# A transformer block on one core: opening the second projection inside the gated embedding that precedes it

## The chip, the cores and the metric

One core of a Trainium2 chip runs one program. Its engines are TensorE (PE; PEld its weight loads), VectorE (DVE), ScalarE (ACT), GpSimd (POOL) and SyncE (SP, here a queue of DMAs); ACT and POOL also issue DMAs. The metric is device time in microseconds, the median of several runs.

## What is computed

Two blocks in a row over 1024 tokens of 1024 numbers. The first block ends with a mixture of experts and a gated per-layer embedding; the second begins with a norm and a projection:

```python
    x = x + hierarchical_moe(...)
    ple_gate = jax.nn.sigmoid(rms_norm(x, norm_ple[l]) @ w_ple_gate[l])
    x = x + ple_gate * (p[l] @ w_ple_proj[l])
# second block
    h = rms_norm_2(x, pre_norm_w[l])
    proj = h @ w_in[l]
```

All in 32-bit floats. Each product is made of three TensorE passes: both operands are split into a rounded high part (ScalarE or GpSimd) and the rest (VectorE or GpSimd), and high x high, high x low, low x high are added up.

## The kernel before

`build_program` runs phases one after the other. Between two phases all engines meet in a barrier and the phase's semaphores are cleared. The change touches the phase `moe_ple` and its successor, the second call of `norm_project` (named pin2).

**End of `moe_ple`, the embedding.** Eight tiles of 128 rows (t = 0 to 7). For a tile, SP loads the rows (L4413) and GpSimd gathers the experts' outputs; VectorE adds them (L4797), ScalarE squares (L4558), VectorE scales by the inverse root (L4812), TensorE transposes (`turn`), VectorE multiplies by the gain (`copy`, L4818), ScalarE rounds (L4565), VectorE takes the rest (L4821). TensorE forms the gate in two halves of 512 columns (`gate_half`, 24 matmuls each), ScalarE takes the sigmoid of each (L4586), VectorE multiplies it by the embedding's product and adds the rows (`finish`, L4844 and L4846), and SP stores the tile into the scratch tensor `x3` (L4417). Every engine has one program order: TensorE does gate half 0 of tile t, turn of t+1, gate half 1; VectorE does copy(t+1), norm(t+2), finish(t); ScalarE does gate half 0, rounding of t+1, gate half 1, square of t+2. SP waits at the end for every store to land (L4441).

**Start of `norm_project`.** After the barrier SP and ACT load half weight blocks (L242, L243), rows of tiles 0 and 1, the identity and the norm weights (L307 to L310); the other tiles and the next weight block follow (L250, L256). TensorE turns the norm weights (L422) and each tile (L429), VectorE multiplies by the gain (`gain_rows`, L369), ScalarE rounds (L314), VectorE takes the rest (`rest`, L373). The first weight block is rounded by ScalarE in two halves (L325, L327) and split by VectorE (L379). Then a tile is multiplied with the block: 24 matmuls (L437). There are 16 column blocks of 353; the second block is rounded and split by GpSimd in one piece each (L292, a drain, L294), and the second block's product waits for that. GpSimd itself issues ten small loads for a later mixer once the last row tile is in, ahead of that split (L2672 to L2677). From the second block on the blocks alternate between two buffers, and results leave through ScalarE (L345) and VectorE (L408).

```python
                pool.tensor_copy(wt[b][0][:, :, :], raw[b][:, :, :])
                pool.drain()
                pool.tensor_tensor(wt[b][1][:, :, :], raw[b][:, :, :], wt[b][0][:, :, :].bitcast(F32), ALU.subtract)\
                    .then_inc(split, 1)
```

## Time and profile before

| what | us |
|---|---|
| median of 3 runs (lowest, highest) | 3122.59 (3118.99, 3128.85) |
| the profiled execution | 3126.39 |
| its span in the trace | 3124.6 |
| TensorE busy in the span | 2866.2 (92%) |
| VectorE, ScalarE, GpSimd busy | 1896.0, 1266.8, 836.4 |
| embedding: first weighing of rows to last addition | 1834.1 to 1957.6 |
| second projection: first instruction, first product | 1961.6, 1976.2 |

Times in the trace count from the span's start. A busy share averages over stages with different limits, so the seam is read from its own rows. The granted clock of TensorE is a share of full speed: 1.00 is 2.4 GHz, 0.50 is 1.2 GHz.

### The profile page before, as it was taken

The page shows a single profiled execution, that of the slowest core. Times are in us where ns is not written, and L with a number is a line of the kernel's source. Part 1 is how long each engine was busy: PE and PEld are TensorE (multiplying, and loading weights), DVE is VectorE, ACT ScalarE, POOL GpSimd, SP SyncE. Part 2 cuts the span into 40 slices and gives each one's busy share as a digit, 9 for nine tenths or more (in the row PEclk, how much of TensorE's full clock was granted, in tenths as well). Part 3 has the DMA queues.
Part 4 walks back from the last instruction along what each step waited for, and adds up shares of the span by engine and source line. Part 5 has one row for each costly group of instructions (what it writes and reads, how often), then busy time and mean ns, then how long its engine had stood idle before and what let it go on. Part 6 is the DMA issues. An engine that isn't in the chain of part 4 may idle for free. (4 is left out here: it accounts for less than half of the span.)

```text
span 3124.6 us, 52543 instructions
## 1 busy us (share of the span) xinstructions
PE 2866.2 (92%) x21080; PEld 2480.9 (79%) x21080; DVE 1896.0 (61%) x2350; ACT 1266.8 (41%) x1819; POOL 836.4 (27%) x602
## 2 busy tenths in 40 slices
PE   7999999888898994999999989799999997967898
PEld 7999997777665883788888867699999965756687
DVE  4365665776566546889899855400467587686412
ACT  3000004555356422788787744311111275443311
POOL 4222312343124102222222110377232152232200
PEclk9999999989899996999999999899999998987999
DMA  5456332111334434999999853636576552232321
GB/s 180 160 194 237 128 120 96 53 33 41 109 122 145 157 122 191 371 402 404 397 400 394 341 204 108 159 130 199 193 229 206 185 193 98 95 107 68 128 71 51
DMA packets 195324, 564.28 MB, mean 181 GB/s; under 512 B 26080, under 2 KB 99680, under 8 KB 168944
## 3 DMA queue, kind: packets, MB, share of 16 engines
q1 hardware_dynamic: 149744, 466.10, 41.5%
q10 hardware_dynamic: 34624, 64.17, 5.6%
q0 software_dynamic: 10752, 31.13, 3.2%
q8 instruction: 148, 2.42, 0.3%
q14 instruction: 56, 0.46, 0.0%
HBM read 442.14 MB, written 126.40 MB: 182 GB/s over the span
## 5 line engine op out<-in xcount | busy, mean ns | idle before, releaser
L437 PE MATMUL pin_psum<-pin_sb_w,pin_sb_hT 128*128 128x354 f32 (+1 forms) x5376 | 981.8, 345 | 15.4 <-DVE pin_sb_hT L373 5.8
L437 PEld LDWEIGHTS pin_psum<-pin_sb_w,pin_sb_hT 128*128 128x128 f32 x5376 | 939.2, 190 | 53.9 <-issue 8.1
L4741 DVE TENSOR_TENSOR moe_sb_wlo<-moe_sb_raw,moe_sb_whi 128x2048 fp32r<-128x2048 f32 x192 | 434.0, 2287 | 71.4 <-ACT moe_sb_whi L4490 71.4
L4490 ACT ACTIVATE moe_sb_whi<-moe_sb_raw 128x2048 fp32r<-128x2048 f32 x192 | 365.2, 1916 | 105.4 <-PE moe_psum L4896 79.7
L345 ACT ACTIVATE pin_sb_xt<-pin_psum,pin_sb_ss 128x353 f32<-128x353 f32 (+1 forms) x112 | 63.4, 587 | 507.6 <-PE pin_psum L437 433.5
L408 DVE TENSOR_SCALAR pin_sb_xt<-pin_psum,pin_sb_ss 128x353 f32<-128x353 f32 (+1 forms) x112 | 69.0, 625 | 293.7 <-PE pin_psum L437 293.5
L4896 PE MATMUL moe_psum<-moe_sb_whi,moe_sb_xhi 128*128 128x512 f32 x512 | 205.3, 401 | 8.4 <-DVE moe_sb_xlo L4745 8.4
L292 POOL CAST pin_sb_w<-pin_sb_raw 128x2832 fp32r<-128x2832 f32 (+1 forms) x26 | 74.5, 2864 | 487.7 <-PE pin_psum L437 464.6
L4896 PE MATMUL moe_psum<-moe_sb_whi,moe_sb_xlo 128*128 128x512 f32 x512 | 202.0, 394 | 0.0
L4896 PE MATMUL moe_psum<-moe_sb_wlo,moe_sb_xhi 128*128 128x512 f32 x512 | 201.6, 394 | 0.0
L294 POOL TENSOR_TENSOR pin_sb_w<-pin_sb_raw,pin_sb_w 128x2832 fp32r<-128x2832 f32 (+1 forms) x26 | 186.4, 7169 | 23.3 <-issue 20.4
L4454 POOL COPY moe_sb_idx<-moe_sb_idx_all 128x1 int32 x30 | 24.6, 819 | 370.2 <-PE moe_psum L4885 370.2
L4896 PEld LDWEIGHTS moe_psum<-moe_sb_whi,moe_sb_xhi 128*128 128x128 f32 x512 | 97.6, 191 | 28.4 <-DVE moe_sb_xlo L4745 5.5
L4896 PEld LDWEIGHTS moe_psum<-moe_sb_whi,moe_sb_xlo 128*128 128x128 f32 x512 | 97.3, 190 | 21.1
L4896 PEld LDWEIGHTS moe_psum<-moe_sb_wlo,moe_sb_xhi 128*128 128x128 f32 x512 | 97.8, 191 | 19.6
L4896 PE MATMUL moe_psum<-moe_sb_whi,moe_sb_ahi 128*128 128x512 f32 x256 | 103.6, 405 | 2.0 <-DVE moe_sb_alo L4749 2.0
L4199 PE MATMUL pin_psum<-states_sb_w_hi,states_sb_mhi 128*128 128x512 f32 x256 | 101.0, 394 | 0.0
L4896 PE MATMUL moe_psum<-moe_sb_whi,moe_sb_alo 128*128 128x512 f32 x256 | 100.9, 394 | 0.0
L4896 PE MATMUL moe_psum<-moe_sb_wlo,moe_sb_ahi 128*128 128x512 f32 x256 | 100.4, 392 | 0.0
L4199 PE MATMUL pin_psum<-states_sb_w_lo,states_sb_mhi 128*128 128x512 f32 x256 | 100.2, 392 | 0.0
L4199 PE MATMUL pin_psum<-states_sb_w_hi,states_sb_mlo 128*128 128x512 f32 x256 | 100.2, 391 | 0.0
L4456 POOL DMA_INDIRECT moe_sb_xb<-scratch_hbuf,moe_sb_idx x30 | 90.2, 3006 | 34.3 <-issue 34.3
(738 smaller groups left out, 5691.6 us busy)
## 6 DMA issues: line engine op xcount, KB each, us to landing
moe_sb_raw<-in_w_gate SPq DMA_DIRECT2D x64, 1024.0 KB, 6.9
moe_sb_raw<-in_w_up SPq DMA_DIRECT2D x64, 1024.0 KB, 7.9
moe_sb_raw<-in_w_down SPq DMA_DIRECT2D x64, 1024.0 KB, 7.4
scratch_proj<-pin_sb_xt ACTq DMA_DIRECT2D x16, 1412.0 KB, 8.7
scratch_proj<-pin_sb_xt ACTq DMA_DIRECT2D x12, 1792.0 KB, 7.0
pin_sb_raw<-in_w_in SPq DMA_DIRECT2D x15, 1412.0 KB, 9.2
pin_sb_raw<-in_w_in SPq DMA_DIRECT2D x11, 1792.0 KB, 8.8
scratch_ybuf<-moe_sb_yb ACTq DMA_DIRECT2D x32, 512.0 KB, 8.4
```

What stands on the lines that cost most here:

```text
L292: pool.tensor_copy(wt[b][0][:, :, :], raw[b][:, :, :])
L294: pool.tensor_tensor(wt[b][1][:, :, :], raw[b][:, :, :], wt[b][0][:, :, :].bitcast(F32), ALU.subtract)\
L345: a.activation(og[b][:, t, :], ps[:, t, 0:width], ACT.Copy, scale=ss[:, 3, t:t + 1]).then_inc(act_free, 1)
L408: v.tensor_scalar(og[b][:, t, :], ps[:, t, 0:width], ss[:, 3, t:t + 1], None, ALU.mult).then_inc(dve_free, 1)
L437: mm = te.matmul(ps[:, t, 0:cols], hT[a_part][:, k, t * P:(t + 1) * P], wt[b][w_part][:, k, :], start=(k == 0 and n == 0), stop=(k == KD - ...
L4199: mm = te.matmul(ps[:, sum_bank(t) + h, :], m[t % 2][:, k, :], v[k][:, h * 512:(h + 1) * 512], start=(k == 0 and i == 0), stop=(k == KM - ...
L4454: pool.tensor_copy(idx[b][:, :], idx_all[:, bass.ds(n, 1)])
L4456: pool.indirect_dma_start(out=xb[b][:, :], out_offset=None, in_=hbuf, in_offset=bass.IndirectOffsetOnAxis(ap=idx[b][:, :].bitcast(U32), ax ...
L4490: s.activation(whi[q][:, :, :], raw[q][:, :, :], ACT.Copy).then_inc(hi, 1)
L4741: tt(wlo[q][:, :, :], raw[q][:, :, :], whi[q][:, :, :].bitcast(F32), ALU.subtract).then_inc(lo, 1)
L4896: mm = te.matmul(out, xp[:, k, :], wp[q][:, w_at, :], start=(first and i == 0), stop=(last and i == 2))
```

## The change

`moe_ple` gets an object `Ahead` that places seven of the next phase's tiles at the addresses that they have there (identity, gain, the rows, the first turned tile, raw, high and low part of the first weight block; the low part lies over the raw). Into these it does the following work during its last tiles.

- SP issues the weight block (after the store of tile 2), identity and gain (after that of tile 4), and reads the finished rows of tiles 0 to 6 back from `x3` (after the stores of tiles 4, 5 and 6), each after its own store has landed. The last store is no longer waited for in this phase; the next one does so before it loads tile 7.
- GpSimd sets the padding column to zero, ScalarE rounds the block in two halves after tiles 4 and 5, VectorE splits it in two halves after tiles 5 and 6.
- TensorE turns the next phase's tile 0 between the two gate halves of tile 7; VectorE multiplies it by the gain; tile 7 is finished in two halves of 512 columns.
- `norm_project` increments the semaphores of what is done, and starts with the rounding of tile 0. Its other weight blocks use the loads as before, tile 7 is loaded ahead of them.
- In the second projection GpSimd's rounding and split of the second block are cut into eight parts of 354 columns.
- The embedding's own weights are placed elsewhere, their low parts partly over the raw ones, so that ScalarE no longer waits for the last split before it moves products out (L4579).

```diff
+class Ahead:
+    TILES = NT - 1
+    def __init__(self, nc, base, places, width, gain, w, stored):
+        self.base, self.width, self.gain, self.w, self.stored = base, width, gain, w, stored
+        cols = width + width % 2
+        at = lambda n, shape, place, dt=F32: nc.alloc_sbuf_tensor_at(f"ahead_{n}", shape, dt, offset=base + 4 * places[place])
+        self.ident, self.gcol, self.xt, self.hg = at("ident", [P, P], "ident"), at("gcol", [P, KD], "gcol"), at("xt", [P, NT, D], "xt"), at("hg", [P, KD, P], "hg0")
+        self.raw, self.hi, self.lo = at("raw", [P, KD, cols], "w01"), at("hi", [P, KD, cols], "w00", F32R), at("lo", [P, KD, cols], "w01", F32R)
...
@@ norm_project, SP @@
+            if ahead:
+                for done in (ident_in, gain_in, first_in, w_in[0], *x_in[0:ahead.TILES]):
+                    sp.sem_inc(done, 16)
...
+                    if ahead:
+                        sp.wait_ge(ahead.stored, 16)
...
-                    for t in range(2, NT):
+                    for t in range(ahead.TILES if ahead else 2, NT):
                         sp.dma_start(xt[:, t, :], x[t * P:(t + 1) * P, :]).then_inc(x_in[t], 16)
@@ norm_project, GpSimd @@
-                pool.tensor_copy(wt[b][0][:, :, :], raw[b][:, :, :])
+                n_parts = KD if ahead and opening(c) else 1
+                parts = [slice(i * KD // n_parts, (i + 1) * KD // n_parts) for i in range(n_parts)]
+                for ks in parts:
+                    pool.tensor_copy(wt[b][0][:, ks, :], raw[b][:, ks, :])
                 pool.drain()
-                pool.tensor_tensor(wt[b][1][:, :, :], raw[b][:, :, :], wt[b][0][:, :, :].bitcast(F32), ALU.subtract)\
-                    .then_inc(split, 1)
+                for ks in parts:
+                    ins = pool.tensor_tensor(wt[b][1][:, ks, :], raw[b][:, ks, :], wt[b][0][:, ks, :].bitcast(F32), ALU.subtract)
+                ins.then_inc(split, 1)
@@ norm_project, VectorE (ScalarE and TensorE likewise for theirs) @@
+            if ahead:
+                v.sem_inc(gained, 1)
+                v.sem_inc(first_split, 1)
+                v.sem_inc(split, 1)
...
-            gain_rows(0)
+            if not ahead:
+                gain_rows(0)
             rest(0)
-            rest_of_first(0, first_split)
+            if not ahead:
+                rest_of_first(0, first_split)
@@ moe_ple, SP @@
+            def load_next(t):
+                sp.wait_ge(l_y_st[t % AHEAD], 16 * (t // AHEAD) + 16)
+                sp.dma_start(n_xt[:, t, :], out[t * P:(t + 1) * P, :]).then_inc(n_x_in if t else n_first_in, 16)
...
+                if t == 2:
+                    sp.dma_start(n_raw[:, :, 0:ahead.width], ahead.w.rearrange("(k p) n -> p k n", p=P)[:, :, 0:ahead.width]).then_inc(n_w_in, 16)
+                if t == 4:
+                    sp.dma_start(n_ident[:, :], g["ident"]).then_inc(n_const_in, 16)
+                    sp.dma_start(n_gcol[:, :], ahead.gain.rearrange("(k p) -> p k", p=P), allow_slow_non_contiguous=True).then_inc(n_const_in, 16)
+                for next_t in {4: (0, 1), 5: (2, 3, 4), 6: (5, 6)}.get(t, ()):
+                    load_next(next_t)
...
-                sp.wait_ge(l_y_st[b], 16 * NT // AHEAD)
+                sp.wait_ge(l_y_st[b], 16 * (NT // AHEAD) - (16 if b == (NT - 1) % AHEAD else 0))
+            sp.wait_ge(n_x_in, 16 * (ahead.TILES - 1))
@@ moe_ple, GpSimd, at its end @@
+            pool.wait_ge(added.sem, added.done(2))
+            pool.memset(n_raw[:, :, ahead.width:], 0.0).then_inc(n_padded, 1)
@@ moe_ple, ScalarE, after norm(t + 2) @@
+                if t in (4, 5):
+                    ks = slice(KD // 2 * (t - 4), KD // 2 * (t - 3))
+                    s.wait_ge(n_w_in, 16)
+                    s.wait_ge(n_padded, 1)
+                    s.activation(n_hi[:, ks, :], n_raw[:, ks, :], ACT.Copy).then_inc(n_high, 1)
...
-                if j >= 2:
-                    s.wait_ge(w_lo, KW)
@@ moe_ple, VectorE @@
-                finish(t)
+                if t < NT - 1:
+                    finish(t)
+                if t in (5, 6):
+                    rest_of_next(t - 5)
+            ve.wait_ge(p_sums, P_ORDER.index(NT - 1) + 1)
+            finish_half(NT - 1, 0)
+            gain_next()
+            finish_half(NT - 1, 1).then_inc(added.sem, 1)
@@ moe_ple, TensorE @@
+            def turn_next():
+                te.wait_ge(n_const_in, 32)
+                te.wait_ge(n_first_in, 16)
+                te.wait_ge(added.sem, added.done(NT - 2))
+                for k in range(KD):
+                    mm = te.transpose(block_of(ps, 6, k), n_xt[:, 0, k * P:(k + 1) * P], n_ident[:, :])
+                mm.then_inc(n_turned, 1)
...
                     gate_half(t, 0)
                     if t + 1 < NT:
                         turn(t + 1)
+                    else:
+                        turn_next()
                     gate_half(t, 1)
```

The new functions of VectorE: `rest_of_next` is one subtraction over half the block (as L379), `gain_next` one multiplication of the turned tile by the gain (as L369), `finish_half` the two lines of `finish` over 512 columns, each half behind its own sigmoid.

## Rows read from the trace of the kernel before

**Rows 1.** Chain that ended last, 1962 to 2208 us: start, length, what

```profile
1962.58 5.88 DMA pin_sb_junk<-in_pre_norm_w
...
1974.39 1.65 DVE pin_sb_w L379
...
1976.17 5.45 PE pin_psum L437 x24
1981.63 0.87 PE pin_psum L429 x8
1982.50 3.90 PE pin_psum L437 x24
...
2015.10 193.11 PE pin_psum L437 x1176
```

**Rows 2.** Windows: length, busy us of each engine, granted clock, DMA

```profile
1840.30:1844.10 3.80, 0.21 (x2) 0.00 (x0) 2.43 (x2) 1.06 (x1) 0.00 (x0) 0.80 0.55 174
1844.10:1849.00 4.90, 4.82 (x11) 3.81 (x12) 3.10 (x6) 1.35 (x3) 1.50 (x2) 0.50 0.05 8
...
1961.60:1976.20 14.60, 4.11 (x18) 3.37 (x18) 4.42 (x5) 3.60 (x3) 2.04 (x6) 0.50 0.87 309
...
1976.20:1979.10 2.90, 2.90 (x10) 2.90 (x11) 2.90 (x3) 1.82 (x2) 0.00 (x0) 0.50 1.01 410
...
2020.00:2420.00 400.00, 397.88 (x2437) 397.60 (x2436) 152.43 (x219) 49.62 (x83) 193.06 (x157) 1.00 0.58 189
```

**Rows 3.** Timeline of ScalarE, then VectorE, tiles 6 and 7 of the embedding

```profile
1939.04 1.28 ACT L4586 ACT_TABLE_LOAD   x1 [3.82 <-DVE moe_sb_xt L4846]
...
1940.83 1.05 ACT L4565 ACTIVATE moe_sb_hThi<-moe_sb_hT 128x1024 fp32r<-128x1024 f32 x1
...
1954.40 0.60 ACT L4586 ACTIVATE moe_sb_l_sg<-moe_psum 128x512 f32<-128x512 f32 x1 [4.84 <-PE moe_psum L4979]
...
1939.06 1.23 DVE L4818 TENSOR_TENSOR moe_sb_hT<-moe_psum,moe_sb_gcol 128x1024 f32<-128x1024 f32 x1
...
1955.09 1.22 DVE L4844 TENSOR_TENSOR moe_sb_l_sg<-moe_sb_l_sg,moe_psum 128x1024 f32<-128x1024 f32 x1 [8.96 <-ACT moe_sb_l_sg L4586]
1956.39 1.23 DVE L4846 TENSOR_TENSOR moe_sb_xt<-moe_sb_xt,moe_sb_l_sg 128x1024 f32<-128x1024 f32 x1
```

**Rows 4.** Timeline of SP's queue at the seam; landings of a tile's store and load

```profile
1957.64 0.32 SPq L4417 DMA_DIRECT2D scratch_x<-moe_sb_xt  x1
1961.59 0.38 SPq L242 DMA_DIRECT2D pin_sb_raw<-in_w_in  x1
...
scratch_x<-moe_sb_xt SPq DMA_DIRECT2D x1, 512.0 KB, 2.6
...
moe_sb_xt<-scratch_x SPq DMA_DIRECT2D x4, 512.0 KB, 4.0
```

**Rows 5.** Timelines of TensorE, VectorE, GpSimd in the first block; landing of a GpSimd load

```profile
2007.71 4.18 PE L437 MATMUL pin_psum<-pin_sb_w,pin_sb_hT 128*128 128x354 f32 x24 [1.32 <-DVE pin_sb_hg L369]
...
2008.78 6.26 DVE L373 TENSOR_TENSOR pin_sb_hT<-pin_sb_hg,pin_sb_hT 128x1024 fp32r<-128x1024 f32 x1 [1.13 <-ACT pin_sb_hT L314]
...
1980.42 0.87 POOL L2672 DMA_DIRECT2D pin_sb_s_prm<-in_s_lambda_re  x1 [16.48 <-DMA pin_sb_xt<-scratch_x]
...
1986.48 1.16 POOL L2677 DMA_DIRECT2D pin_sb_s_bc<-in_s_b_im  x1
...
2007.71 6.25 POOL L294 TENSOR_TENSOR pin_sb_w<-pin_sb_raw,pin_sb_w 128x2832 fp32r<-128x2832 f32 x1 [17.39 <-issue]
...
pin_sb_s_bc<-in_s_b_im POOLq DMA_DIRECT2D x1, 128.0 KB, 20.8
```

**Rows 6.** Timelines of VectorE and GpSimd in the first projection

```profile
40.24 1.72 DVE L373 TENSOR_TENSOR pin_sb_hT<-pin_sb_hg,pin_sb_hT 128x1024 fp32r<-128x1024 f32 x1 [1.12 <-ACT pin_sb_hT L314]
...
40.85 2.27 POOL L546 TENSOR_TENSOR pin_sb_rg<-pin_sb_rope,pin_sb_gains 128x512 f32<-128x512 f32 x1
```

**Rows 7.** Groups by line and shape, VectorE: busy us, mean ns

```profile
L4749 DVE TENSOR_TENSOR moe_sb_alo<-moe_psum,moe_sb_ahi 128x512 fp32r<-128x512 f32 x2 | 1.4, 688 | 0.7 <-ACT moe_sb_ahi L4502 0.7
```

More of the change, by code:

```diff
@@ L167, in block_of, with norm_project @@
     return ps[:, b + j // 4, (j % 4) * P:(j % 4 + 1) * P]
-def norm_project(nc, name, x, gain, w, width, out, pad_rows, ident_d, aside=None, follow=None):
+class Ahead:
[6 more added lines that the diff above has]
+        self.raw, self.hi, self.lo = at("raw", [P, KD, cols], "w01"), at("hi", [P, KD, cols], "w00", F32R), at("lo", [P, KD, cols], "w01", F32R)
+def norm_project(nc, name, x, gain, w, width, out, pad_rows, ident_d, aside=None, follow=None, ahead=None):
     HK = KD // 2
@@ L179, in norm_project @@
     with Phase(nc, name, follow.PLACES if follow else None, follow.WORDS if follow else 0) as ph:
-        ident = ph.sb("ident", [P, P])
-        gcol = ph.sb("gcol", [P, KD])
-        xt = ph.sb("xt", [P, NT, D])
-        hg = [ph.sb(f"hg{b}", [P, KD, P]) for b in range(2)]
+        ident = ahead.ident if ahead else ph.sb("ident", [P, P])
+        gcol = ahead.gcol if ahead else ph.sb("gcol", [P, KD])
+        xt = ahead.xt if ahead else ph.sb("xt", [P, NT, D])
+        hg = [ahead.hg if ahead and b == 0 else ph.sb(f"hg{b}", [P, KD, P]) for b in range(2)]
         junk = ph.sb("junk", [P, D])
@@ L188, in norm_project @@
         raw = [ph.sb(f"raw{b}", [P, KD, cols]) for b in range(2)]
-        wt = [[ph.sb(f"w{b}{part}", [P, KD, cols], F32R) for part in range(2)] for b in range(2)]
+        wt = [[ahead.hi, ahead.lo] if ahead and b == 0 else [ph.sb(f"w{b}{part}", [P, KD, cols], F32R) for part in range(2)] for b in range(2)]
         og = [xt[:, :, 512 * b:512 * b + width] for b in range(2)]
@@ L362, in _ @@
         def _(v):
-            v.wait_ge(gain_turned, 1)
-            v.tensor_copy(gcol[:, :], ps[:, 5, 0:KD])
-            v.drain()
+            if ahead:
+                v.sem_inc(gained, 1)
+                v.sem_inc(first_split, 1)
+                v.sem_inc(split, 1)
+            else:
+                v.wait_ge(gain_turned, 1)
+                v.tensor_copy(gcol[:, :], ps[:, 5, 0:KD])
+                v.drain()
             def gain_rows(t):
@@ L379, in rest_of_first @@
                 v.tensor_tensor(wt[0][1][:, ks, :], raw[0][:, ks, :], wt[0][0][:, ks, :].bitcast(F32), ALU.subtract).then_inc(sem, 1)
-            gain_rows(0)
+            if not ahead:
+                gain_rows(0)
             rest(0)
-            rest_of_first(0, first_split)
+            if not ahead:
+                rest_of_first(0, first_split)
             gain_rows(1)
-            rest_of_first(1, split)
+            if not ahead:
+                rest_of_first(1, split)
             for t in range(2, NT):
@@ L421, in _ @@
             te.wait_ge(gain_in, 16)
-            te.transpose(ps[:, 5, 0:KD], g8, ident[0:KD, 0:KD]).then_inc(gain_turned, 1)
+            if ahead:
+                te.sem_inc(gain_turned, 1)
+                te.sem_inc(turned, 1)
+            else:
+                te.transpose(ps[:, 5, 0:KD], g8, ident[0:KD, 0:KD]).then_inc(gain_turned, 1)
             def turn(t):
@@ L443, in multiply @@
                 if isinstance(c, int) and c == 0:
-                    turn(0)
+                    if not ahead:
+                        turn(0)
                     for t in range(NT):
@@ L4261, in token_marks, with moe_ple @@
     return np.concatenate([row, block, tile, np.arange(P, dtype=np.float32)[:, None]], axis=1).astype(np.float32)
-def moe_ple(nc, L, cst, hbuf, ybuf, x, p, out, g):
+def moe_ple(nc, L, cst, hbuf, ybuf, x, p, out, g, ahead):
     KW, NR, AHEAD = KD + 2, 4, 4
@@ L5006, in body @@
                         turn(t + 1)
+                    else:
+                        turn_next()
                     gate_half(t, 1)
```

73 lines of the change are left out of this document (51 added, 22 removed).

## The prediction, made before the changed kernel ran

> **What bounds the kernel now.** I read the chain of waits first, for the seam between the embedding phase and the second projection, then the windows over it (TensorE's busy time and granted clock), then the timelines of the engines that hand over there. In the chain the reader is to see that from 1961.5 us, when all engines leave the barrier, the end is set for 7 us by loads (the last is the 4 KB of norm weights, 5.88 us), then by the turn, gain, rounding and splitting of weights and rows in series, and that the first product starts only at 1976.17 [rows 1]. In the windows TensorE has 4.11 us of work in 14.6 us there, at the lower of its two clock levels (0.50, 1.2 GHz) [rows 2]. Before that lies the end of the embedding: the last sigmoid at 1954.40, two full-width VectorE passes to 1957.62 [rows 3], the store, its landing, the barrier [rows 4]. At the end of the first block, VectorE's split of the last rows takes 6.26 us, where a pass of that width takes 1.23 [rows 3], beside a 6.25 us GpSimd subtraction, and TensorE resumes only when it ends, 2015.10 [rows 1, 5]. Behind that TensorE is busy 397.88 of 400 us at full clock [rows 2]: what is gained ahead of 2015 is kept.
>
> **The change, part by part.**
>
> *In the embedding's loop.* ScalarE's two roundings of half a weight block stand behind tiles 4 and 5, where ScalarE next waits 3.82 us; a 1024-wide rounding takes 1.05, so these, 1416 wide, some 1.4 [rows 3]: nothing. Their waits hold up the sigmoid behind them only if the weights are late; those are issued two tiles earlier, after tile 2's store. VectorE's half splits cost 1.65 us each [rows 1]. The first stands behind finish(5), just ahead of the gain of tile 7 that VectorE takes up at 1939.06, so that moves to 1940.70 and ends at 1941.93; ScalarE's rounding there starts at 1940.83 today, held 0.5 us by the sigmoid, so it moves only to 1941.95, and TensorE's last tile by **+1.1** [rows 3]. The second stands behind finish(6), in front of an idle of 8.96 us [rows 3]: nothing. GpSimd's padding is last in its queue: nothing. TensorE's turn of the next phase's first tile, between the two halves of the last gate product, has its operands long before (issued behind tile 4's store, three tiles before): **+0.87** [rows 1], and the second half stands behind it. The wait that the new placement of tiles drops (ScalarE's for the last weight split) stands ahead of the loop's first tile, which waits for gathered rows all the same: nothing, or a little gained. SP's loads of finished rows wait at most for a store's 2.6 us landing [rows 4]; behind them is only the next store, a half product later.
>
> *The end of the phase.* Last sigmoid 1954.40+1.1+0.87=1956.4. Then 0.69 us to VectorE's start as now, and half a multiply and half an addition instead of whole ones. A 512-wide VectorE pass with a PSUM operand takes 0.69 us, a 1024-wide one 1.22 [rows 3, 7], the gap between two 0.08: 0.69x2+0.08=1.46, done at 1958.55, **0.93 later** than today. Store issue 0.34. Today the next phase's first instruction comes 1.35 us after the store has landed (1957.64+2.6=1960.24, then 1961.59 [rows 4]); the landing is no longer waited for, so 1958.9+1.35=1960.2: **-1.4**. If the barrier needs the 1.35 after the landing only in part, -2.0; if something else there still waits for it, +0.9.
>
> *The start of the projection.* One ScalarE rounding (1.05), one VectorE split (1.23 [rows 3]) and hand-overs of 0.2 lead to the first product: 1960.2+2.5=1962.7, not 1976.17. SP's eleven semaphore increments have no row; each costs between nothing and what a DMA issue on SP takes (0.32 [rows 4]), so the sixth, which frees the second tile's turn, comes after 0 to 1.9 us, and with the turn (0.87, twice that at the lower clock) TensorE is free at 0.9 to 3.6: hidden, or +1.1; I take hidden, since an increment moves no data. The first product took 5.45 us, low clock for 2.9 us of it; a steady one 3.90 [rows 1, 2]. TensorE now pauses some 4 us, and the trace has such a pause: 3.8 us with hardly a matmul, and then 4.9 us at 0.50 [rows 2]. With 0.34 us a matmul at that level (8.6 of the 24 in 2.9 us) that is 14.4 matmuls, and the other 9.6 take 1.56: 6.5. I take 6.0, between these two; 3.9 if the clock holds, 8.2 if it stays low throughout. 1962.7+6.0, then the turn 0.87, gives 1969.5 for the second product, not 1982.50: **-13.0** in all so far. The remaining six tiles keep their pitch.
>
> *The end of the first block.* Without the GpSimd subtraction VectorE's split of the last rows would end at 2008.78+1.23=2010.0, ahead of the product before (2007.71+3.90=2011.6), so TensorE would go on at 2011.6: **-3.5**. The subtraction is now in eight parts, 354 wide: 0.78 us each by 6.25/8, at most 1.57 by a 512-wide one that itself had to wait (2.27x354/512 [rows 6]). I take 0.85. VectorE then waits for one part at most, and even the upper end fits into the 1.6 us that it has. That it gets in between is what the first projection shows: amid GpSimd's back-to-back subtractions a split took only 1.72 us, and the 512-wide one that began 0.6 us after it was drawn out to 2.27 [rows 6]. Eight parts of rounding are hidden: GpSimd stands still for 17.39 us behind its rounding. That standstill ends when its own ten loads have landed (1986.48+20.8=2007.3, next instruction 2007.71), 27.3 us after the first of them went out [rows 5]. They go out when the last row tile has landed. Now SP issues that at 1961.5, behind the store; a tile of rows lands in 4.0 us [rows 4], so the loads start at 1965.5, have landed by 1992.8, and the parts, with two passes of VectorE between them, end by 2001.5. The second block opens at 2002.5 (2015.10+3.90-16.5). Nothing lost, by a thin 1 us; were the tile to take twice that, the parts would end 3 us late.
>
> **Sum:** +1.1+0.87-1.1 (halves) -2.3 (landing) -11.6 (start) -3.5 = **-16.5**. The profiled execution took 3126.4 us, 1.8 outside the span: 3109.9. It is 3.8 above the median of the runs shown (3122.6), so in those terms **3106.1**.
>
> **Rivals.**
> *The stall stays* (0.16). VectorE waits behind all eight parts, or the parts end late and the second block waits. For it: 1 us of room. Against: the case of taking turns [rows 6]. The gain is 13.0, the time 3109.6. The Trainium skill, SBUF — State Buffer, SBUF: two separate sides, says that whichever of the two engines starts first holds the shared ports for the whole instruction and the other is blocked fully; it does not say who is next when one of many short ones ends, so by it alone this rival is as likely as the forecast. The trace agrees on the whole instruction: VectorE's split ended 1.08 us after GpSimd's end (2015.04, 2013.96 [rows 5]).
>
> *The loop pays* (0.12). The second half of the embedding now moves 5 MB more (a weight block of 1412 KB and seven tiles of 512). If tiles 6 and 7 came 4 us late each, their landing (4.0) doubled, the loop would lose 8: 16.5-8=8.5 gained, 3114. Against: these rows are issued ahead of the new loads in the same queue.
>
> *Not what it says* (0.04). The barrier waits for the last store's landing after all: 2.3 less, 3108.4.
>
> *Slower* (0.04). GpSimd's ten small loads now run beside two weight blocks issued together and the last rows. The second block needs the eighth part by 2002.5; from 2019.0 on the kernel is slower than before. With the last of those loads issued at 1971.5 (6 us after the first, as now) and 9 us for the parts, that takes a landing of 38.5 us in place of 20.8. At three times today's, 62.4, the parts would start at 2034 and end at 2043: 24 slower, 3147. Against: the same loads stood behind the same two blocks before, and they start 15 us earlier now.
>
> **Numbers.** The forecast (all of it within its bounds) has 0.64. Its own range: from -19 (clock holds, shorter barrier) to -13 (low clock throughout, late increments), 3103.5 to 3109.5. With the spread of the median of the three runs (3119 to 3129) and the rivals on the weak side: 3100 to 3114. 0.3% is 9.4 us, about what a measurement of this kernel can tell from no change. Faster by more: nearly all of the forecast, 0.14 of the stall, the late store, a little of the loop: 0.82. Same: the rest of these, 0.14. Slower: 0.04.
>
> **What would show it.** Right: the barrier left at about 1960.2, first product within 3 us of it, at 0.50 first; second product near 1969.5; VectorE's last split of rows under 2.2 us; TensorE without a wait between last product of block one and block two; the gain of tile 7 some 1.6 us later than today. Wrong: last gate product more than 3 us later than 1954.4; a first projection product later than 1965; TensorE waiting on GpSimd's eighth part.

## The result, and the profile after

The changed kernel takes 3101.23 us (median of 8 runs, 3096.36 to 3106.44), the kernel before beside it 3119.64 (8 runs, 3111.77 to 3128.85): a ratio of 0.9932, interval 0.9915 to 0.9949, or 21.2 us gained (15.9 to 26.5); the two medians differ by 18.4. Run once more beside other kernels it gave 0.9928 (0.9909 to 0.9947). The forecast was 3106.1 and a gain of 16.5: right in direction and in most of its steps, too small in the sum. 3101.23 lies in the range of 3100 to 3114; by the ratio, taken from the median of 3119.64, it is 3098.4, 1.6 below the low end.

The profiled execution took 3096.36 us, span 3094.2. Comparisons below are of intervals, not of times from the start. An interval that serves throughout: from the first load of the down weights (1772.05 before, 1771.76 after) to the **opening**, the first product of the projection's second block (2020.63 and 2001.70). It was 248.58 us and is 229.94: 18.6 less.

The prediction put the opening of the kernel before at 2019.0, the end of the last wait plus a product of 3.90. The trace has that product at 5.53 us, at a mean granted clock of 0.69. TensorE in the kernel before, then the window of that product there and in e_before_again, the same kernel executed once more, where the clock held (columns as in [rows 2]):

```profile
2015.10 6.17 PE L437 MATMUL pin_psum<-pin_sb_w,pin_sb_hT 128*128 128x354 f32 x27 [3.21 <-DVE pin_sb_hT L373]
```

```profile
2015.09:2020.62 5.53, 5.52 (x24) 5.53 (x25) 1.80 (x5) 3.60 (x7) 1.98 (x9) 0.69 0.79 263
2015.08:2019.09 4.01, 4.00 (x24) 4.00 (x25) 1.81 (x5) 3.60 (x7) 0.94 (x5) 1.00 1.00 326
```

In this document the opening is the start of the second block's first product, read from each trace. The expectations below were written with it some 4 us after the start of the product before it, which is too early where the clock fell: 64.6 and 69.9 there are 66.2 and 72.7 here.

The loop and the end of the embedding, VectorE's timeline of the changed kernel from the finish of tile 5 on, against [rows 3]:

```profile
1936.59 1.63 DVE L4928 TENSOR_TENSOR ahead_lo<-ahead_raw,ahead_hi 128x1416 fp32r<-128x1416 f32 x1
1938.29 1.23 DVE L4887 TENSOR_TENSOR moe_sb_hT<-moe_psum,moe_sb_gcol 128x1024 f32<-128x1024 f32 x1
...
1949.74 1.22 DVE L4933 TENSOR_TENSOR ahead_hg<-moe_psum,ahead_gcol 128x1024 f32<-128x1024 f32 x1
1954.69 0.69 DVE L4921 TENSOR_TENSOR moe_sb_l_sg<-moe_sb_l_sg,moe_psum 128x512 f32<-128x512 f32 x1 [3.73 <-ACT moe_sb_l_sg L4650]
1955.45 0.69 DVE L4923 TENSOR_TENSOR moe_sb_xt<-moe_sb_xt,moe_sb_l_sg 128x512 f32<-128x512 f32 x1
```

The half split (L4928) stands ahead of tile 7's gain (L4887), as reckoned, and the last pass ends 2.1 us after the last sigmoid (1954.06; before 3.2). From the store of tile 0 to that sigmoid the loop takes 85.04 us in place of 82.84.

SP's queue and TensorE across the seam, against [rows 4] and [rows 1]:

```profile
1956.17 0.32 SPq L4469 DMA_DIRECT2D scratch_x<-moe_sb_xt  x1
1959.14 0.32 SPq L274 DMA_DIRECT2D ahead_xt<-scratch_x  x1
```

```profile
1958.52 1.94 PE L473 MATMUL pin_psum<-ahead_ident,ahead_xt 128*128 128x128 f32 x8 [4.50 <-SPq L261]
1960.48 0.66 PE L481 MATMUL pin_psum<-ahead_hi,pin_sb_hT 128*128 128x354 f32 x1
...
1976.96 0.43 PE L481 MATMUL pin_psum<-ahead_hi,pin_sb_hT 128*128 128x354 f32 x1 [1.33 <-DVE pin_sb_hT L410]
...
1992.88 0.43 PE L481 MATMUL pin_psum<-ahead_hi,pin_sb_hT 128*128 128x354 f32 x1 [1.32 <-DVE pin_sb_hg L406]
2001.70 2.53 PE L481 MATMUL pin_psum<-pin_sb_w,pin_sb_hT 128*128 128x354 f32 x14 [0.72 <-POOL pin_sb_w L322]
```

The next phase's first instruction starts at 1958.03, 1.86 us after the last store's issue (3.95 before), and the first product 2.45 us after that, where it had taken 14.6. The second turn is the 1.94 us in front of it: its eight passes at the lower clock level just cover rounding and split of tile 0. Two waits are new, 1.33 us in the middle of the block and 0.72 us for GpSimd at the opening; the 3.21 us in front of the last product, and with them its low clock, are gone.

Windows (columns as in [rows 2]) over the pause, the first product's start, its rest, and 400 us from the opening:

```profile
1953.90:1958.50 4.60, 0.12 (x1) 0.01 (x1) 1.38 (x2) 0.99 (x2) 0.45 (x3) 0.98 0.28 114
1958.50:1962.00 3.50, 3.46 (x14) 3.09 (x15) 2.45 (x2) 0.90 (x2) 1.58 (x3) 0.54 0.57 158
1962.00:1965.00 3.00, 3.00 (x20) 3.00 (x19) 1.23 (x1) 1.97 (x3) 0.00 (x0) 1.00 1.03 363
2001.70:2401.70 400.00, 397.88 (x2445) 397.59 (x2446) 154.15 (x220) 51.16 (x87) 194.66 (x164) 1.00 0.60 196
```

After 4.6 us of pause the clock is near 0.50 (1.2 GHz) for 3.5 us, more than half of which is the turn, so the first product took 4.57 us, not 6.0. Now the chain that ended last:

```profile
1959.14 4.35 DMA ahead_xt<-scratch_x
1963.49 2.39 issue
1965.88 1.69 POOL pin_sb_s_prm L2717 x2
...
1973.32 4.35 POOL pin_sb_w L319 x8
1977.68 15.72 issue
1993.40 7.36 POOL pin_sb_w L322 x7
2000.76 0.90 POOLq L2732
...
2001.70 28.33 PE pin_psum L481 x173
```

Before, this stretch of the chain was loads, VectorE and TensorE [rows 1]; now it is GpSimd from end to end: loads, rounding, a standstill that ends 0.5 us after the last of its ten loads has landed (1992.93), subtraction. That is what the experiments had to weigh.

### The profile page after: what moved, and what is told of

Its sections match the earlier page's. It is cut to its first block and busy times, and to the rows that moved or that the text cites. A ratio compares the mean times of both kernels' runs of the same rounds, so it can differ in the third digit from the quotient of the medians.

```text
span 3094.2 us, 52569 instructions
## 1 busy us (share of the span) xinstructions
PE 2856.1 (92%) x21079; PEld 2468.4 (80%) x21079; DVE 1900.8 (61%) x2351; ACT 1267.3 (41%) x1819; POOL 839.2 (27%) x617
## 5 line engine op out<-in xcount | busy, mean ns | idle before, releaser
L481 PE MATMUL pin_psum<-pin_sb_w,pin_sb_hT 128*128 128x448 f32 (+1 forms) x3840 | 724.8, 350 | 9.8 <-DVE pin_sb_hT L410 2.8
L481 PEld LDWEIGHTS pin_psum<-pin_sb_w,pin_sb_hT 128*128 128x128 f32 x3840 | 682.5, 189 | 48.6 <-issue 5.6
L481 PE MATMUL pin_psum<-ahead_hi,pin_sb_hT 128*128 128x354 f32 x1024 | 253.2, 326 | 2.7 <-DVE pin_sb_hT L410 1.3
L481 PEld LDWEIGHTS pin_psum<-ahead_hi,pin_sb_hT 128*128 128x128 f32 x1024 | 180.4, 188 | 3.5 <-DVE pin_sb_hT L410 2.0
L377 ACT ACTIVATE pin_sb_xt<-pin_psum,pin_sb_ss 128x448 f32<-128x448 f32 x48 | 29.8, 635 | 357.0 <-PE pin_psum L481 285.0
L481 PE MATMUL pin_psum<-ahead_lo,pin_sb_hT 128*128 128x354 f32 x512 | 166.5, 325 | 0.0
L319 POOL CAST pin_sb_w<-pin_sb_raw 128x3584 fp32r<-128x3584 f32 (+2 forms) x26 | 58.1, 2259 | 395.4 <-PE pin_psum L481 372.1
L448 DVE TENSOR_SCALAR ahead_xt<-pin_psum,pin_sb_ss 128x353 f32<-128x353 f32 x64 | 36.7, 583 | 192.5 <-PE pin_psum L481 192.4
L322 POOL TENSOR_TENSOR pin_sb_w<-pin_sb_raw,pin_sb_w 128x3584 fp32r<-128x3584 f32 (+2 forms) x26 | 144.2, 5557 | 19.0 <-issue 16.9
L4990 PEld LDWEIGHTS moe_psum<-moe_sb_whi,moe_sb_xlo 128*128 128x128 f32 x512 | 97.3, 190 | 21.3
L4990 PEld LDWEIGHTS moe_psum<-moe_sb_wlo,moe_sb_xhi 128*128 128x128 f32 x512 | 97.7, 191 | 19.7
```

The costliest lines, as they stand in the source:

```text
L319: pool.tensor_copy(wt[b][0][:, ks, :], raw[b][:, ks, :])
L322: ins = pool.tensor_tensor(wt[b][1][:, ks, :], raw[b][:, ks, :], wt[b][0][:, ks, :].bitcast(F32), ALU.subtract)
L448: v.tensor_scalar(og[b][:, t, :], ps[:, t, 0:width], ss[:, 3, t:t + 1], None, ALU.mult).then_inc(dve_free, 1)
L481: mm = te.matmul(ps[:, t, 0:cols], hT[a_part][:, k, t * P:(t + 1) * P], wt[b][w_part][:, k, :], start=(k == 0 and n == 0), stop=(k == KD - ...
L4990: mm = te.matmul(out, xp[:, k, :], wp[q][:, w_at, :], start=(first and i == 0), stop=(last and i == 2))
```

## The experiments

Five stretches were read in each execution: the start to the first load of the down weights; from there to the store of tile 0; on to the last sigmoid; on to the opening; on to the projection's last product (and, not shown, the rest). In us:

| kernel | start | to store 0 | to sigmoid | to opening | to last product |
|---|---|---|---|---|---|
| before | 1772.1 | 99.5 | 82.8 | 66.2 | 481.3 |
| e_before_again | 1771.4 | 97.8 | 84.0 | 65.9 | 477.0 |
| e_before_3 | 1769.2 | 98.3 | 82.8 | 66.9 | 477.2 |
| e_before_4 | 1765.9 | 99.1 | 82.8 | 63.2 | 481.4 |
| e_before_placed | 1772.2 | 98.1 | 82.8 | 72.7 | 477.9 |
| e_before_parts | 1767.2 | 100.0 | 84.0 | 62.4 | 478.7 |
| e_before_parts_2 | 1770.3 | 97.7 | 82.8 | 62.6 | 480.9 |
| after | 1771.8 | 97.3 | 85.0 | 47.6 | 476.2 |
| e_after_again | 1776.4 | 97.9 | 85.2 | 46.8 | 478.0 |
| e_wait_back | 1766.5 | 99.4 | 84.7 | 47.3 | 477.4 |
| e_one_piece | 1761.6 | 97.9 | 85.0 | 51.1 | 476.7 |
| e_store_waited | 1764.0 | 97.8 | 85.1 | 48.0 | 476.2 |
| e_whole_finish | 1765.1 | 98.2 | 85.3 | 47.8 | 475.7 |
| e_split_after | 1772.0 | 98.1 | 84.1 | 48.1 | 477.2 |
| e_turn_after | 1771.2 | 99.6 | 84.1 | 51.1 | 477.1 |
| e_rows_after | 1761.2 | 97.9 | 85.1 | 51.7 | 479.8 |
| e_paced | 1768.0 | 97.8 | 84.1 | 46.3 | 475.9 |
| e_zeros_late | 1776.6 | 97.8 | 84.4 | 46.3 | 478.3 |

The reader sees first what chance does: the start, the same instructions in all, spreads over 15 us. Only differences that go with the edit count. The kernels from "after" on start the projection early, the seven above do not. A **collision** below is a split of rows by VectorE that is drawn out, or made to wait, while GpSimd rounds or splits the second block.

**The wait that was dropped.** e_wait_back restores it in the changed kernel, e_before_placed drops it (with the new placement) in the kernel before.

```diff
             def keep_p(j):
                 s.wait_ge(p_sums, j + 1)
+                if j >= 2:
+                    s.wait_ge(w_lo, KW)
```

> ScalarE waits again for the last weight split before it moves products 2 to 5 out. Read: from the first expert's last output product being under way (load of the down weights, 1789.5) to the store of tile 0. It took 81.8 us before the change and 79.6 after. Theory A, the dropped wait is worth those 2.3 us, which the forecast put at nothing or a little: 81.5 to 82.0 here, and the seam (store of tile 5 to first product of the second block, 65.0) unchanged within 0.3. Rival B, the 2.3 us are chance (DMA arrivals, TensorE's clock in the two executions): 79.3 to 80.3 here.

> The kernel before with one part of the change alone: the embedding's weights placed elsewhere and ScalarE's wait for the last split dropped. Read: from the first issue of the down weights to the store of tile 0, 99.5 us before, 97.3 to 98.1 in the four kernels without that wait, 99.4 with it. Theory A, the dropped wait alone does that: 97.3 to 98.2 here, and from the last sigmoid to the second block's opening 64.6 as before. Rival B, it needs something else of the change (other loads, other queues): 99.2 to 99.7. Beside it, from that opening to the end of the span: 1105.6 before, 1092.5 to 1104.3 in the five kernels with the change. If that is spread between executions, any value there can come; if the change makes it, 1105 or more.

99.4 (81.7 in the terms of the first text) and 98.1: as theory A had it in both, though e_before_placed missed its other half, an unchanged way to the opening (see below). But the kernel before run again gave 97.8 with the wait, and e_turn_after 99.6 without. Over all, 98.8 with it (7 executions) and 98.0 without (11), each over more than 2 us: on average it is worth some 0.8 us, and the 2.3 of the first pair were mostly chance.

**Eight parts or one.** e_one_piece undoes them in the changed kernel; e_before_parts has them alone.

```diff
-                n_parts = KD if ahead and opening(c) else 1
+                n_parts = 1
```

> GpSimd rounds and splits the second block in one piece each again, everything else as changed. Theory A, the eight parts are what removes the stall: VectorE's last split of rows takes over 6 us again (1.47 with parts), TensorE waits some 3 us for it, and the second block opens 3.1 us later (68.1 us after the store of tile 5 in place of 65.0). Rival B, with the new phases the two no longer meet or the second block is held by GpSimd alone: the split under 2.2 us and 65.0 to 65.5. Beside it: VectorE's split of tile 3, drawn out to 3.66 us by the eight rounding parts, stays drawn out beside one piece of 2.6 us (3.0 to 3.7).

VectorE's splits of tiles 3 and 7 and GpSimd's two pieces in e_one_piece:

```profile
1963.80 3.42 DVE L410 TENSOR_TENSOR pin_sb_hT<-pin_sb_hg,pin_sb_hT 128x1024 fp32r<-128x1024 f32 x1 [1.13 <-ACT pin_sb_hT L343]
...
1984.27 5.78 DVE L410 TENSOR_TENSOR pin_sb_hT<-pin_sb_hg,pin_sb_hT 128x1024 fp32r<-128x1024 f32 x1 [1.13 <-ACT pin_sb_hT L343]
...
1963.49 2.64 POOL L319 CAST pin_sb_w<-pin_sb_raw 128x2832 fp32r<-128x2832 f32 x1
1982.71 6.26 POOL L322 TENSOR_TENSOR pin_sb_w<-pin_sb_raw,pin_sb_w 128x2832 fp32r<-128x2832 f32 x1 [16.58 <-issue]
```

Theory A: the split is 5.78 us again (1.47 in parts), TensorE waits 2.73, the product behind that wait takes 5.46 us at a mean clock of 0.70, and the opening comes at 51.1 (68.4 after the store of tile 5). The split of tile 3 is drawn out by one rounding piece (3.42) as by eight (3.66): that collision comes from where the rounding falls, not from the parts.

> The kernel before with one part of the change alone: GpSimd rounds and splits the second block in eight parts. Theory A, the parts take the subtraction's stall away and cap what the rounding costs: no split of rows over 3.8 us, and 60.5 to 63 us from the last sigmoid to the opening (64.6 and 69.9 in one piece); in time 3 to 8 us below the kernel before (ratio 0.9974 to 0.9990). Rival B, what the parts give is taken back by GpSimd itself, which ends later in parts: 64 or more, ratio above 0.9995.

> The kernel before with GpSimd's work in eight parts, once more: 62.3 from the last sigmoid to the opening in its first execution. Theory A, the parts cap every collision, so it stays within 61.8 to 63.5 wherever the chain falls. Rival B, it varies as the kernel in one piece does: 61.8 to 67.

62.4 and 62.6, longest splits 1.72 and 1.47: theory A, twice. In time the parts alone measured 0.9976 (0.9963 to 0.9988), 7.5 us, where the seam shows 3.0 (65.6 is the mean of four executions of the kernel before). Both profiled executions (3115.95, 3122.41) were slower than that kernel's median of 12, 3110.56; what the others saved is not in these traces and stays open.

**What holds the opening.** Three edits undo one thing each that the change does ahead of the barrier.

e_store_waited (SP at the end of the embedding):

```diff
             sp.wait_ge(n_x_in, 16 * (ahead.TILES - 1))
+            sp.wait_ge(ahead.stored, 16)
```

e_split_after (the block is loaded ahead, but rounded by ScalarE and split by VectorE in the projection):

```diff
-                    s.activation(n_hi[:, ks, :], n_raw[:, ks, :], ACT.Copy).then_inc(n_high, 1)
...
-                if t in (5, 6):
-                    rest_of_next(t - 5)
...
+                    a.activation(wt[0][0][:, ks, :], ahead.raw[:, ks, :], ACT.Copy).then_inc(first_high, 1)
...
+            rest_of_first(0, first_split)
             gain_rows(1)
+            rest_of_first(1, split)
```

e_whole_finish:

```diff
-            finish_half(NT - 1, 0)
             gain_next()
-            finish_half(NT - 1, 1).then_inc(added.sem, 1)
+            finish(NT - 1)
```

> The embedding phase waits for its last store to land, as before the change. Theory A, the landing stood on the path in full but for the part that overlapped: from the issue of that store to the next phase's first instruction 3.9 us (1.86 without the wait), the second block opens 2.0 us later (67.0 after the store of tile 5). Rival B, the barrier's own work hides the landing: 1.9 to 2.4 and 65.0 to 65.5.

> The weight block is loaded ahead, but rounded and split in the projection, as before the change. Theory A, the loads are the larger part of what the early start brings: the loop gains 1.0 back (no half split ahead of tile 7's gain), the first product starts some 4.3 us after the barrier (2.4 with the splitting done) and waits in its middle for the second half, and the second block opens 67 to 68.5 us after the store of tile 5 (65.0), 2 to 3.5 us of the 15. Rival B, rounding and splitting are the larger part: 71 us or more.

> The last tile is finished in one piece again, the gain of the next phase's tile 0 ahead of it. Theory, and no rival gives another value: from the last sigmoid's start to the issue of the last store 3.2 us (2.1 in halves), and since GpSimd's chain starts with that store, the opening of the second block 1.1 us later too (48.5 to 48.9 after the last sigmoid in place of 47.3 to 47.6); rival B, the delay meets the idle behind the barrier and is hidden: 47.6 or less.

In e_store_waited the store goes out at 1949.03, the projection's first tile load at 1954.16 (5.1 us later, 3.0 in the changed kernel), and:

```profile
1953.52 1.94 PE L473 MATMUL pin_psum<-ahead_ident,ahead_xt 128*128 128x128 f32 x8 [6.64 <-SPq L261]
1986.98 0.43 PE L481 MATMUL pin_psum<-ahead_hi,pin_sb_hT 128*128 128x354 f32 x1 [1.32 <-DVE pin_sb_hg L406]
1994.92 2.26 PE L481 MATMUL pin_psum<-pin_sb_w,pin_sb_hT 128*128 128x354 f32 x13
```

The landing costs its 2.1 us at the barrier (6.64 of pause, not 4.50), as theory A says, and yet the opening comes only 0.4 to 1.2 us later (48.0 against 47.6 and 46.8; 65.3 after the store of tile 5, rival B's number). The two lines to see are the missing ones, the 1.33 us wait on a split of rows and the wait for GpSimd. TensorE came later and met neither. Nor did GpSimd's chain come later: it first stores three zero rows, which landed 5.2 us after the barrier here and 6.4 to 7.3 in the nine other executions that issue them first and start early, and its small loads went out 0.7 us behind that landing. e_whole_finish is nearly the same: 1.1 us later at the store, 47.8 at the opening, its collision down to 0.34 (nearly rival B's number). And e_split_after starts its first product 1.8 us later, wins 0.95 in the loop, meets no collision, and opens 132.2 us after the store of tile 0 against 132.7 and 132.1: rounding and splitting ahead bring nothing as it stands; what the early start brings is in the loads (64.4 after the store of tile 5: below even theory A's price). GpSimd's last part ended 43.6 to 45.7 us after the last store's issue in the changed kernel (two executions) and these three. TensorE's chain is about as long: 45.9 and 46.0 in the two without a collision, 43.1 in the changed kernel without its 1.6 us of collision and its wait for GpSimd.

Two further edits ask the same of the rest of the early work.

e_turn_after (tile 0 turned and multiplied by the gain in the projection):

```diff
-                    else:
-                        turn_next()
...
-            gain_next()
...
-            if not ahead:
-                gain_rows(0)
+            gain_rows(0)
...
-                    if not ahead:
-                        turn(0)
+                    turn(0)
```

e_rows_after (of the rows only tile 0 is read back during the embedding):

```diff
-    TILES = NT - 1
+    TILES = 1
...
-                for next_t in {4: (0, 1), 5: (2, 3, 4), 6: (5, 6)}.get(t, ()):
+                for next_t in {4: (0,)}.get(t, ()):
```

> The next phase's first tile is turned and multiplied by the gain in the projection, not in the embedding. Theory A, the second block's opening is held by GpSimd's chain, which starts with the last store (45.2 to 46.0 us from the issue of that store to the opening in four kernels, whether the work on the way was done ahead or not), so most of what is undone is not felt: from the store of tile 0 to the last sigmoid 84.1 (85.0 with the turn), first product 3 to 4 us later (7.5 to 8.5 us after the last store in place of 4.3), but the opening at 46 to 47.5 us after the last store. Rival B, TensorE's chain sets it: 48.5 to 49.5.

> Of the finished rows only tile 0 is read back during the embedding; tiles 1 to 7 are loaded in the projection, behind the last store. Theory A, the rows are on the path twice: the turn of tile 1 stands ahead of the first product and waits for a landing (4 us), so the first product comes 8 to 9.5 us after the last store (4.3), and GpSimd's chain starts with the landing of the last of seven tiles (landing some 5 us later than now): the second block opens 50 to 53 us after the last store (45.5). Rival B, the rows land behind the first product: it stays at 4.3 to 5 us, and the opening below 47.

e_turn_after opens 49.0 us after the last store: rival B. GpSimd was done at 2002.7, TensorE came at 2005.95. So the early turn is felt, 2.6 to 3.2 us from store 0 to opening after the 0.9 that it costs in the loop. In e_rows_after TensorE's second turn waits for a landing and the opening for GpSimd:

```profile
1952.33 1.97 PE L473 MATMUL pin_psum<-ahead_ident,ahead_xt 128*128 128x128 f32 x8 [8.17 <-DMA ahead_xt<-scratch_x]
...
1995.91 19.34 PE L481 MATMUL pin_psum<-pin_sb_w,pin_sb_hT 128*128 128x354 f32 x108 [2.97 <-POOL pin_sb_w L322]
```

First product 7.6 us after the last store (4.3), opening at 49.6: theory A's mechanism, a little cheaper than put (8 and 50 at the least). The rows are worth 4.1 to 4.7 us from store 0 to the opening.

**The kernel before, again.** e_before_placed had paid 72.7 to the opening. Its TensorE waits:

```profile
1990.61 5.57 PE L437 MATMUL pin_psum<-pin_sb_w,pin_sb_hT 128*128 128x354 f32 x24 [3.50 <-DVE pin_sb_hT L373]
2015.19 9.08 PE L437 MATMUL pin_psum<-pin_sb_w,pin_sb_hT 128*128 128x354 f32 x38 [3.82 <-DVE pin_sb_hg L369]
```

Two collisions, each followed by a stretch at the lower clock level. Does the kernel before pay that often, and did the forecast read a lucky execution?

> The kernel before, unchanged, executed once more, since the placement alone gave 69.9 us from the last sigmoid to the opening of the second block where the execution read first gave 64.6: there a second split of rows met GpSimd's rounding (5.83 us, TensorE waited 3.50) and the other met the subtraction a tile earlier (4.83, TensorE waited 3.82). Theory A, GpSimd's chain falls at another place between VectorE's splits in every execution, so the kernel before pays one collision or two: anything from 64.4 to 70. Rival B, the placement made the second collision: 64.4 to 65.0, one split over 2 us.

> The kernel before, unchanged: how often GpSimd's work on the second block costs it more than in the execution read first. From the last sigmoid to the opening of the second block it took 64.6 and 65.8, and 69.9 with the embedding's weights placed elsewhere. Theory A, the collisions differ between executions: one of the three executions asked for now has 67 or more, and their mean is 66 or more. Rival B, 64.4 to 66 in all three.

> As the one before it: theory A 64.4 to 70 with a mean of the three at 66 or more, rival B 64.4 to 66.

65.9, 66.9, 63.2. For the first, theory A's wide bounds hold and rival B's do not: two splits are over 2 us (2.59 and 6.47), though only the second costs much. Of the other two neither reaches 67, so theory A falls. Rival B's bounds miss the 63.2, and the 66.9 too as the opening is read here (65.4 with a product of 4 us). With a stall of 3.0 to 3.4 us in three of four executions, one costly collision is the rule, and the 72.7 stays a single case. What varies besides is the clock behind the stall: the last product took 5.53 and 5.37 us in two of the three, 4.00 in the other. e_before_4 shows the rarer other side; VectorE, then GpSimd:

```profile
2002.29 1.23 DVE L373 TENSOR_TENSOR pin_sb_hT<-pin_sb_hg,pin_sb_hT 128x1024 fp32r<-128x1024 f32 x1 [1.12 <-ACT pin_sb_hT L314]
...
2002.56 7.11 POOL L294 TENSOR_TENSOR pin_sb_w<-pin_sb_raw,pin_sb_w 128x2832 fp32r<-128x2832 f32 x1 [18.39 <-issue]
```

VectorE was there 0.27 us earlier, so GpSimd waited (7.11 for 6.25), and the split took 1.23; TensorE had no stall there, but 1.61 us of wait at the opening for ScalarE to move products out. The Trainium skill, SBUF — State Buffer, SBUF: two separate sides, says that the first of the two to start holds the ports for its whole instruction; these rows and the 5.78 above agree. One row does not fit so simply: the first collision of e_before_placed is a split that began 2.2 us before GpSimd's rounding, while GpSimd was issuing a load, and yet took 5.83 us and ended 1.1 us behind that rounding. What held it at its start is open.

**Toward a better version.** e_paced moves the first half split behind the finish of tile 6, lets GpSimd's small loads go without waiting for tile 7, and sends the rounding out in pairs behind VectorE's splits. e_zeros_late also issues GpSimd's zero rows behind those loads (`pool.dma_start(out[i:i + 1, :] ...)`, L300, moved behind `aside.gpsimd(pool, c)`).

```diff
-                        pool.wait_ge(x_in[NT - 1], 16)
+                        pool.wait_ge(x_in[ahead.TILES - 1 if ahead else NT - 1], 16)
...
-                for ks in parts:
+                for i, ks in enumerate(parts):
+                    if n_parts > 1 and i % 2 == 0:
+                        pool.wait_ge(low, 3 + i // 2)
                     pool.tensor_copy(wt[b][0][:, ks, :], raw[b][:, ks, :])
...
-                if t in (5, 6):
-                    rest_of_next(t - 5)
+                if t == 6:
+                    rest_of_next(0)
+                    rest_of_next(1)
```

> The changed kernel with three edits that the runs so far point to: the first half split of the next weight block stands behind the finish of tile 6, not ahead of tile 7's gain; GpSimd's small loads no longer wait for the last row tile; its rounding parts go out in pairs, each behind one of VectorE's splits of rows. Theory A, the loop gets its 1.0 back (83.9 to 84.1 us from the store of tile 0 to the last sigmoid, 85.0 changed), the collision (1.33) and the wait for GpSimd (0.72) go: no TensorE wait on the split of tile 3 or on GpSimd, 45.4 to 46.0 us from the last sigmoid to the opening (47.64), so 3 us less in all: ratio to the kernel before 0.9915 to 0.9930 if the change itself gives 0.9932 by a mean of 8 executions, and below the changed kernel run beside it. Rival B, the subtraction's parts now fall between three or four splits of rows and hold TensorE there: 47 or more.

> The changed kernel, unchanged, beside the others of this call. From the store of tile 0 to the last sigmoid 85.0 to 85.3, from there to the opening of the second block 47.2 to 48.2; ratio to the kernel before within 0.9915 to 0.9949. The part of the span behind the opening was 1092.5 in the execution read first and 1097.3 to 1104.3 in the others: if the first was a fast one by chance, 1096 or more here.

> The kernel with paced rounding, and GpSimd's stores of three zero rows issued behind its small loads instead of ahead of them. Without the wait for the last row tile the loads still went out 7.6 us after the barrier, 5.6 us after the zero rows were issued. Theory A, GpSimd waits there for its own zero rows to land: the loads go out within 2 us of the barrier, GpSimd's subtraction starts 4 us or more earlier than 37.9 us after the last sigmoid, no wait of TensorE for GpSimd at the opening, 45.2 to 46.0 us from the last sigmoid (46.3 with the zero rows ahead). Rival B, something else holds the loads: 5 us or more after the barrier as before.

In e_paced the loop has its 1.0 us back (84.1) and the collision is gone; 0.39 us of wait for GpSimd are left, and 46.3 to the opening is just above theory A's 46.0. Without its wait for tile 7 GpSimd still issued the loads no sooner (7.9 us after the barrier). e_after_again has its 85.2 in the loop; its 46.8 is below the bounds set, as TensorE met no wait for GpSimd there. In e_zeros_late:

```profile
1963.88 0.90 POOL L2725 DMA_DIRECT2D pin_sb_s_prm<-in_s_lambda_re  x1 [0.62 <-SPq L261]
...
1971.25 1.59 POOL L299 DMA_DIRECT2D scratch_proj<-pin_sb_zero  x3
1989.61 3.47 POOL L327 CAST pin_sb_w<-pin_sb_raw 128x354 fp32r<-128x354 f32 x8 [16.78 <-DMA pin_sb_raw<-in_w_in]
1996.77 8.30 POOL L330 TENSOR_TENSOR pin_sb_w<-pin_sb_raw,pin_sb_w 128x354 fp32r<-128x354 f32 x8 [3.69 <-issue]
```

The loads go out 1.1 us after the barrier (7.9 in the changed kernel): GpSimd had stood behind its own zero rows, and the row tile that the chain names only happened to land near it. The other traces say the same: in the nine executions with the zero rows first and the rows read ahead, the loads go out 0.71 us after the last zero row has landed. But now the weight block lands at 1989.56, 25.3 us after its issue (7.6 in e_paced), and behind the rounding GpSimd stands still once more, until its zero rows have landed (1996.18). So the subtraction, and with it the opening (46.3), is where it was, and theory A's 45.2 to 46.0 is missed. In time e_paced is 0.9936 (0.9918 to 0.9955), e_zeros_late 0.992 (0.9893 to 0.9948), the changed kernel beside e_paced 0.9928: 1.4 to 2.3 us of trace (from the store of tile 0 to the opening) that a measurement does not tell apart, so e_paced's expected ratio below the changed kernel's was not met.

## Why the prediction was right in kind and too small

**Point by point, in its order.** *Loop +1.97*: measured +2.0 on average (82.8, in one of four executions 84.0, to 85.0 and 85.2); moving the half split or the turn away takes back some 1.0 each. *Halves -1.1* and *landing -2.3*: -1.1 and -2.1 at the barrier, right by row; at the opening most of it is not felt, as e_whole_finish and e_store_waited show. *Start*: the first product 2.45 us after the barrier (2.5). *First product 6.0 us*: 4.57, since the turn ahead of it took up half of the stretch at the low level; a term oversized by 1.4. *Remaining tiles keep their pitch; rounding in parts is hidden*: failed, TensorE waited 0.3 to 1.4 us at one tile in six of the nine executions that start early with the rounding unpaced. *End of block -3.5*: the last split took 1.47 and 1.33, the wait is gone; e_one_piece brings back 3.4 to 4.2 of opening. The forecast took the product behind the wait at 3.90, where the execution that it read had 5.53, so there the term was 1.6 too small; on average the wait and that product gave 3.3. *GpSimd by 1 us of room*: there is none, 0.72 and 0 us of wait in the two executions, 0.32 in e_wait_back, because the loads go out 2.4 us later than the landing that was held to start them; the zero rows were the step left out. TensorE waiting on the eighth part was one of the prediction's own signs of being wrong. *The dropped wait, nothing or a little*: some 0.8.

These errors cancel, and that is luck. From the down weights to the opening four executions of the kernel before took 247.3 on average (245.1 to 248.6), two of the changed one 229.9 and 229.9: **-17.4, where the sum said -16.5**. Of the 17.4, 1.1 lies ahead of the store of tile 0, where the sum had nothing. From there on it is -16.3, by a first product 1.7 better than its term (-1.2 for +0.5), which pays for the collision of 1.5 that the sum did not have.

**The step that failed** is "behind that TensorE is busy 397.88 of 400 us at full clock: what is gained ahead of 2015 is kept". Kept it was; but with it the forecast had the projection's other fifteen blocks take as long as before, a term put at nothing. From the opening to the last product they took 479.2 us on average in the seven executions without the early start (477.0 to 481.4) and 477.1 in the eleven with it (475.7 to 479.8): another **-2.1**, between ranges that overlap. TensorE's waits in that stretch, before and after:

```profile
PE pin_psum L3879 <- DVE states_sb_acum L3515: 2.6, 1, 2.6
PE pin_psum L437 <- DVE pin_sb_xt L408: 2.1, 1, 2.1
```

```profile
PE pin_psum L481 <- DVE ahead_xt L448: 2.1, 1, 2.1
PE pin_psum L481 <- POOL pin_sb_w L322: 0.7, 1, 0.7
PE pin_psum L3924 <- DVE states_sb_acum L3560: 0.4, 1, 0.4
```

The wait on the copy of `acum`, some 452 us after the opening, is 0.7 to 2.6 us in the seven (mean 1.8) and 0 to 1.5 in the eleven (0.6): 1.2 of the 2.1. It stands past the 400 us window that the prediction read. Another 1.0 is clock. The seven have eight stretches of some 3.4 us at 0.50, the eleven six. Three of the eight follow the wait on `acum`, in the executions where it took 2.2 to 2.6 us, and none of the six does. The execution of before is one of the three, 0.83 in the window over it against 1.00 after:

```profile
2471.00:2481.00 10.00, 7.41 (x37) 7.12 (x36) 6.64 (x15) 3.12 (x5) 0.00 (x0) 0.83 0.46 140
```

```profile
2453.00:2463.00 10.00, 9.58 (x63) 9.17 (x62) 4.66 (x12) 4.08 (x8) 2.20 (x2) 1.00 0.83 225
```

The other five follow a wait that all eighteen executions have (last section); five of seven against five of eleven can be chance. (The sixth of the eleven stands at the opening of e_rows_after.) Why VectorE comes to the copy earlier was not settled: the loads of the last convolution group go out 444.0 us after the opening before and 440.5 after, and what paces them was not tried. The stages behind the projection do not differ (621.5 and 621.8), nor, within 15 us of spread, does the start (1769.7 and 1768.6). 17.4 and 2.1 make 19.5, inside both measured intervals; the 2 to 3 us up to their middles stay unattributed.

**The range** failed by the same: its low end allowed 19 us in the seam and 3.5 for the spread, and nothing for a stretch that reads as steady, nor for a low clock behind the stall that goes.

**The rivals.** The stall did not stay, the loop did not pay in its loads, the barrier did not wait for the store. The slower case was near in kind: GpSimd's chain did become the last to arrive, by 0.7 us.

## What to carry to other kernels

Work pulled ahead of a barrier pays only until the next chain is as long: here GpSimd's own loads and stores held the second block, so that 1 to 2 us saved at the store or in the splitting came back as waits. Undo each part and read the opening, not the part. And a gain ahead of a steady stretch should be followed to the end of that stretch: waits at its far end can move with it.

## What the runs showed that was not expected

- GpSimd, cutting its rounding into eight parts, does not let VectorE in between them at once: a split of rows that began 0.07 us behind the first part took 3.66 us, beside eight parts that took 4.50 with it; it was the seventh part that was drawn out (1.51 us, the others some 0.5). In e_wait_back, where the split began 0.7 us into the rounding, it was the seventh again (1.48). Between parts of the subtraction (1 us each) a split got in at the next part and took 1.47.
- The same wait of about 2 us (1.9 to 2.1), some 324 us after the opening, was followed by some 3.4 us at 0.50 in ten of the eighteen executions and left the clock at 1.00 in the other eight.
- A weight block issued 0.4 us behind GpSimd's first small load landed 25.3 us later (e_zeros_late). With the zero rows first, and the small loads going out 6.4 us behind the block, it landed in 7.6 (e_paced) and 8.0 (the changed kernel).
